# First norms of a decoder trunk: squares issued ahead, constant matmuls in TensorE's gaps, an earlier gate for the first weights

### What is the reference?

```python
def rms_norm(x, g):
    xf = x.astype(jnp.float32)
    y = xf * lax.rsqrt(jnp.mean(xf * xf, axis=-1, keepdims=True) + RMS_EPS)
    return (y * g.astype(jnp.float32)).astype(x.dtype)

def swiglu(x, w_gate, w_up, w_down):
    return (jax.nn.silu(x @ w_gate) * (x @ w_up)) @ w_down

for i in range(DEPTH):
    x = x + 0.5 * swiglu(rms_norm(x, ffn1_norm[i]), ffn1_w_gate[i], ffn1_w_up[i], ffn1_w_down[i])
    hn = rms_norm(x, mix_norm[i])
    # even layer: Conformer convolution module; odd layer: short gated convolution
    m, nb = mixer(hn)
    x = x + m
    x = x + 0.5 * swiglu(rms_norm(x, ffn2_norm[i]), ffn2_w_gate[i], ffn2_w_up[i], ffn2_w_down[i])
return rms_norm(x, final_norm), ...
```

### What was edited?

The gate of the first weight load waits for the first piece of the first x tile, not the second. `pieces_in` is split into `pieces_sq` (the squares on ScalarE) and `pieces_sum` (the matmuls with ones). `warm_up(n)` puts n matmuls of the matrix of ones into a PSUM bank that nobody reads: 5, 2, 2 and 6 behind the four pieces of the first tile, 0 and 10 behind the two pieces of the second. The squares of the third tile are issued two items ahead of their sums. The multiplications of the first three norms are emitted at once and not through the queue. Squares of the fourth and fifth tile are issued after items 5, 7, 9, 11 and not 7, 9, 10, 12, and the sum of the fourth after item 11 and not 12. In `sq_chunk` the square of the first chunk goes through the rotating buffers too, and the first add makes the accumulator from two squares. The last two chunks of the output are stored as one pair, and the two queues of the last tile's stores change places.

```diff
@@ -267,7 +267,7 @@
                 slot, ftk = self.free_slots.pop(0)
                 src, shape, _ = self.units[v]
                 dst = slot_view(slot, shape)
-                gate = [ld_x[0, 1]] if v == 0 else []
+                gate = [ld_x[0, 0]] if v == 0 else []
                 tk = P.emit("pool", (lambda e, dst=dst, src=src: e.dma_start(out=dst, in_=src)),
                             waits=[ftk] + gate, sem="w%d" % slot, amount=16)
                 self.load_tk[v] = tk
@@ -367,6 +367,19 @@
     ones_tk = P.emit("dve", lambda e: e.memset(ONES, 1.0))
     P.wait("pe", ones_tk)
 
+    def warm_up(n):
+        if n == 0:
+            return
+        (b,) = PS.get(1)
+        PS.wait_free(b)
+        w = TILES[0][1]
+        tk = None
+        for j in range(n):
+            tk = P.emit("pe", (lambda e, b=b, w=w: e.matmul(
+                psum[:, b, 0:w], ONES, ONES[:, 0:1].broadcast_to([128, w]), start=True, stop=True)),
+                sem="auto" if j == n - 1 else None)
+        PS.release(b, tk)
+
     class Norm:
         def __init__(self, gcol, final=False):
             self.gcol = gcol
@@ -377,6 +390,8 @@
             self.accb = {}
             self.add_tk = {}
             self.tail_sq = None
+            self.nsq = 0
+            self.used = {}
 
         def sq_chunk(self, ti, m, tk):
             t0, w = TILES[ti]
@@ -387,40 +402,56 @@
                 self.tail_sq = a
                 return
             nr = self.ring.shape[1] - 1
-            buf = self.ring[:, 0 if m == 0 else 1 + (m - 1) % nr, :]
+            n = self.nsq
+            self.nsq += 1
+            buf = self.ring[:, 1 + n % nr, :]
             last = m == (KC - 3 if split else KC - 1)
-            guard = acc_free[0] if m == 0 else (self.add_tk.get((ti, m - nr)) if m > nr else acc_free[0])
+            guard = self.used[n - nr] if n >= nr else acc_free[0]
             a = P.emit("act", (lambda e, m=m, t0=t0, w=w, buf=buf: e.activation(
                 out=buf[:, 0:w], in_=X[:, m, t0:t0 + w], func=AF.Square)), waits=[tk, guard, sq_free[0], sq_guard[0]])
-            self.sq[ti, m] = a
+            self.sq[ti, m] = (a, buf, n)
             if m == 0:
                 return
             acc = self.ring[:, 0, :]
+            a0, in0, n0 = self.sq[ti, m - 1]
+            if m > 1:
+                in0 = acc
             accb = self.accb.get(ti, ACCB)
             bfree = accb_free.get(ti in self.accb) if last else None
-            self.add_tk[ti, m] = P.emit("pool", (lambda e, w=w, buf=buf, acc=acc, accb=accb, last=last: e.tensor_tensor(
-                out=accb[:, 0:w] if last else acc[:, 0:w], in0=acc[:, 0:w], in1=buf[:, 0:w], op=ALU.add)),
-                waits=[self.sq[ti, 0], a, self.add_tk.get((ti, m - 1)), bfree])
+            self.add_tk[ti, m] = self.used[n] = P.emit("pool", (
+                lambda e, w=w, buf=buf, in0=in0, acc=acc, accb=accb, last=last: e.tensor_tensor(
+                    out=accb[:, 0:w] if last else acc[:, 0:w], in0=in0[:, 0:w], in1=buf[:, 0:w], op=ALU.add)),
+                waits=[a0, a, self.add_tk.get((ti, m - 1)), acc_free[0] if m == 1 else None, bfree])
+            if m == 1:
+                self.used[n0] = self.used[n]
             if last:
                 acc_free[0] = self.add_tk[ti, m]
                 self.sq[ti] = self.add_tk[ti, m]
 
-        def pieces_in(self, ti):
+        def pieces_sq(self, ti):
+            t0, w = TILES[ti]
+            n = KC // X_PIECES[ti]
+            self.sq_in = []
+            for j in range(X_PIECES[ti]):
+                c0 = j * n
+                self.sq_in.append(P.emit("act", (lambda e, t0=t0, w=w, c0=c0, n=n: e.activation(
+                    out=SQ[:, c0:c0 + n, 0:w], in_=X[:, c0:c0 + n, t0:t0 + w], func=AF.Square)),
+                    waits=[ld_x[ti, j], sq_free[0]]))
+
+        def pieces_sum(self, ti, warm):
             t0, w = TILES[ti]
             n = KC // X_PIECES[ti]
             bank = PS.stat()
             PS.wait_free(bank)
             p1 = None
-            for j in range(X_PIECES[ti]):
-                c0 = j * n
-                a = P.emit("act", (lambda e, t0=t0, w=w, c0=c0, n=n: e.activation(
-                    out=SQ[:, c0:c0 + n, 0:w], in_=X[:, c0:c0 + n, t0:t0 + w], func=AF.Square)),
-                    waits=[ld_x[ti, j], sq_free[0]])
-                P.wait("pe", a)
-                for c in range(c0, c0 + n):
-                    p1 = P.emit("pe", (lambda e, c=c, w=w, bank=bank: e.matmul(
-                        psum[:, bank, 0:w], ONES, SQ[:, c, 0:w], start=(c == 0), stop=(c == KC - 1))),
-                        sem="auto" if c == KC - 1 else None)
+            for c in range(KC):
+                if c % n == 0:
+                    P.wait("pe", self.sq_in[c // n])
+                p1 = P.emit("pe", (lambda e, c=c, w=w, bank=bank: e.matmul(
+                    psum[:, bank, 0:w], ONES, SQ[:, c, 0:w], start=(c == 0), stop=(c == KC - 1))),
+                    sem="auto" if c == KC - 1 else None)
+                if c % n == n - 1:
+                    warm_up(warm[c // n])
             sq_free[0] = p1
             self.stat[ti] = (bank, p1)
 
@@ -461,10 +492,9 @@
                 out=dst[:, c, t0:t0 + w], in0=X[:, c, t0:t0 + w], scalar=ccol(gcol + c), in1=psum[:, bank, 0:w],
                 op0=ALU.mult, op1=ALU.mult)), waits=[c_tk, self.rs_tk])
             if self.final:
-                single = ti == NT - 1 and c >= KC - 2
-                if single or c % 2 == 1:
-                    c0 = c if single else c - 1
-                    out_tks.append(P.emit("act" if ti == NT - 1 and c in (3, KC - 1) else "sp", (lambda e, c0=c0, c=c, t0=t0, w=w: e.dma_start(
+                if c % 2 == 1:
+                    c0 = c - 1
+                    out_tks.append(P.emit("act" if ti == NT - 1 and c in (1, 5) else "sp", (lambda e, c0=c0, c=c, t0=t0, w=w: e.dma_start(
                         out=ydst[:, c0:c + 1, t0:t0 + w], in_=X[:, c0:c + 1, t0:t0 + w])),
                         waits=[d], sem="out", amount=16))
             if c == KC - 1:
@@ -522,18 +552,18 @@
         nrm.ring = view(O_CB, [8, 512], F32)
         nrm.accb = {3: view(O_RS + 3072, [512], BF16)}
 
-        def norm_in(ti):
-            nrm.pieces_in(ti)
+        def norm_in(ti, warm):
+            nrm.pieces_sum(ti, warm)
             nrm.rstd(ti)
             for c in range(KC):
-                later.append((nrm, ti, c))
-
-        norm_in(0)
-        need(0)
+                nrm.apply(ti, c)
+
+        nrm.pieces_sq(0)
+        norm_in(0, (5, 2, 2, 6))
+        nrm.pieces_sq(1)
         acquire(0)
         waiting = [products(hj, 0) for hj in (0, 1)]
-        norm_in(1)
-        need(1)
+        norm_in(1, (0, 10))
         for it in waiting:
             gate(*it)
         acquire(2)
@@ -541,12 +571,14 @@
         order = [(0, 1), (1, 1), (2, 0), (3, 0), (2, 1), (3, 1)]
         order += [(hj, 2) for hj in range(4)] + [(hj, ti) for ti in range(3) for hj in (4, 5)]
         order += [(2 * jp + j, ti) for jp in range(3) for ti in (3, 4) for j in range(2)]
-        squares = {7: (3, 0), 9: (3, 4), 10: (4, 0), 12: (4, 4)}
-        sums = {12: 3, 14: 4}
+        squares = {5: (3, 0), 7: (3, 4), 9: (4, 0), 11: (4, 4)}
+        sums = {11: 3, 14: 4}
         for i, (hj, ti) in enumerate(order):
             gate(*products(hj, ti))
+            if i == 1:
+                nrm.pieces_sq(2)
             if i == 3:
-                norm_in(2)
+                norm_in(2, (0, 0))
             if i in squares:
                 tt, c0 = squares[i]
                 for c in range(c0, c0 + 4):
```

### Where does the old version spend its time?

One profiled execution on the slowest core, in us unless ns is written; L12 is line 12 of the kernel. 1 busy time (PEld: TensorE's weight loads), 2 busy tenths in 40 slices (PEclk: granted clock), 3 DMA queues, 4 the chain that ended last, 5 costly groups with the idle time before them and its releaser, 6 DMA issues.

```text
span 2378.5 us, 33574 instructions; the slowest of 8 cores (2372.1 to 2378.5 us)
## 1 busy us (share of the span) xinstructions
PE 2336.4 (98%) x14218; PEld 1293.1 (54%) x14218; DVE 937.6 (39%) x1613; ACT 576.8 (24%) x1027; POOL 442.1 (19%) x462
## 2 busy tenths in 40 slices
PE   6999999999999999999999999999999999999997
PEld 2555555555545555555555555555555555555554
DVE  2342232374577242232352423225655634224226
ACT  3401101342475101101341010113322420110123
POOL 1300000340565000000340000004200510000014
PEclk9999999999999999999999999999999999999999
DMA  9243323348402253423333334331434144234325
GB/s 210 31 56 36 45 27 36 36 58 171 81 2 36 27 54 36 44 29 36 37 41 36 40 37 51 36 38 18 56 36 37 20 52 50 33 36 49 35 25 143
DMA packets 187174, 116.44 MB, mean 49 GB/s; under 512 B 8208, under 2 KB 184496, under 8 KB 187024
## 3 DMA queue, kind: packets, MB, share of 16 engines
q0 software_dynamic: 167968, 90.66, 33.2%
q1 hardware_dynamic: 18640, 22.99, 3.6%
q10 hardware_dynamic: 416, 0.64, 0.1%
HBM read 183.29 MB, written 14.88 MB: 83 GB/s over the span
## 4 chain that ended last, share of the span: by engine, by line
PE 93%; DVE 3%; ACT 2%; DMA 1%; POOL 1%; issue 1%; DVEq 0%; SPq 0%; POOLq 0%; ACTq 0%
PE ps L590 26%; PE ps L584 26%; PE ps L629 24%; PE ps L1113 7%; PE ps L1236 2%; PE ps L756 2%; PE ps L750 2%; PE ps L997 2%; PE ps L939 2%; DVE arena L460 1%; DMA arena<-ffn_w_up 0%; PE ps L843 0%; DVE arena L881 0%; DVE arena L632 0%; ACT arena L393 0%
## 5 line engine op out<-in xcount | busy, mean ns | idle before, releaser
L584 PE MATMUL ps<-arena 128*128 128x412 bf16 (+1 forms) x3520 | 693.6, 339 | 8.4 <-DVE arena L460 8.2
L590 PE MATMUL ps<-arena 128*128 128x412 bf16 (+1 forms) x3520 | 688.9, 339 | 1.1 <-DMA arena<-ffn_w_up 1.1
L601 DVE TENSOR_TENSOR arena<-arena,ps 128x412 bf16<-128x412 f32 (+1 forms) x440 | 256.9, 584 | 930.8 <-ACT arena L599 930.7
L629 PE MATMUL ps<-arena 128*128 128x412 bf16 (+1 forms) x3520 | 618.8, 338 | 0.0
L599 ACT ACTIVATE arena<-ps 128x412 f32<-128x412 f32 (+1 forms) x440 | 226.6, 515 | 1352.7 <-PE ps L590 1352.6
L584 PEld LDWEIGHTS ps<-arena 128*128 128x128 bf16 x3520 | 344.9, 98 | 286.7 <-DVE arena L460 15.4
L590 PEld LDWEIGHTS ps<-arena 128*128 128x128 bf16 x3520 | 345.1, 98 | 272.8 <-issue 2.7
L629 PEld LDWEIGHTS ps<-arena 128*128 128x128 bf16 x3520 | 343.7, 98 | 270.5
L632 DVE SCALAR_TENSOR_TENSOR arena<-ps,arena 128x412 f32<-128x412 f32 (+1 forms) x480 | 280.4, 586 | 241.9 <-PE ps L629 241.5
L401 POOL TENSOR_TENSOR arena<-arena 128x412 f32<-128x412 f32 (+3 forms) x222 | 236.2, 1064 | 203.8 <-ACT arena L393 186.6
L460 DVE SCALAR_TENSOR_TENSOR arena<-arena,ps 128x412 bf16<-128x412 f32 (+3 forms) x280 | 170.3, 636 | 92.0 <-ACT ps L453 92.0
(11 more groups left out here) (79 smaller groups left out, 785.9 us busy)
## 6 DMA issues: line engine op xcount, KB each, us to landing
arena<-ffn_w_gate POOLq DMA_DIRECT2D x44, 512.0 KB, 8.3
arena<-ffn_w_up POOLq DMA_DIRECT2D x44, 512.0 KB, 10.4
arena<-ffn_w_down POOLq DMA_DIRECT2D x32, 512.0 KB, 8.9
yT<-arena SPq DMA_DIRECT2D x16, 412.0 KB, 4.7
arena<-ffn_w_down POOLq DMA_DIRECT2D x16, 384.0 KB, 8.2
arena<-a_w_pw POOLq DMA_DIRECT2D x12, 512.0 KB, 11.5
arena<-b_w_in POOLq DMA_DIRECT2D x12, 512.0 KB, 9.3
vb<-arena SPq DMA_DIRECT2D x8, 512.0 KB, 5.5
```

The costliest lines, as they stand in the source:

```text
L584: P.emit("pe", (lambda e, k=k, jj=jj, t0=t0, w=w, bg=bg, wgv=wgv: e.matmul(psum[:, bg, 0:w], wgv[:, k, jj * 128:(jj + 1) * 128], XN[:, k, ...
L590: pk = P.emit("pe", (lambda e, k=k, jj=jj, t0=t0, w=w, bu=bu, wuv=wuv: e.matmul(psum[:, bu, 0:w], wuv[:, k, jj * 128:(jj + 1) * 128], XN[: ...
L601: dd = P.emit("dve", (lambda e, s=s, w=w, bu=bu, hj=hj, t0=t0: e.tensor_tensor(out=HB[:, hj, t0:t0 + w], in0=ST[:, s, 0:w], in1=psum[:, bu ...
L629: pk = P.emit("pe", (lambda e, jj=jj, mm=mm, t0=t0, w=w, b=b, wdv=wdv, n=n: e.matmul(psum[:, b, 0:w], wdv[:, jj, mm * 128:(mm + 1) * 128], ...
```

### How long did it take before?

| what | value |
|---|---|
| median of 3 runs | 2380.83 us (2380.26 to 2380.9) |
| profiled execution, time | 2380.29 us |
| profiled execution, span of the slowest core | 2378.5 us |
| spans of the 8 cores | 2372.1 to 2378.5 us |
| TensorE matmul busy | 2336.4 us (98%) |
| ScalarE busy | 576.8 us (24%) |
| VectorE busy | 937.6 us (39%) |
| GpSimd busy | 442.1 us (19%) |
| TensorE share of the chain that ended last | 93% |

### Faster or slower?

Run time stayed within half a per cent, down by 0.39%.

| kernel | median of all | executions compared |
|---|---|---|
| before | 2380.86 us | 2379.74 to 2380.9 |
| after | 2371.31 us | 2370.39 to 2371.93 |

By these medians the change makes the kernel 9.5 us faster; by the ratio, 0.9961 with an interval of 0.9945 to 0.9977, it is 9.3 us. The profiled execution's slowest core fell from a span of 2378.5 to 2369.5 us, and the mean of the eight cores from 2376.1 to 2368.6 us.

A forecast was written before the change was run, and what follows sets the result against it. TensorE, busy 98% of the span, was taken as the bound, with gains in the first 100 us. Terms 1.5 + 2 + 1 + 4 + 0.5 made 9 us, less 1 for contention: 8 us, 2372.8 us, range 2368.5 to 2377.0.

The forecast's parts named there:

- The third tile's squares: Third tile's norm: squares issued two items ahead leave the chain, saving 3 us plus about 1 us of slow products behind.
- The ring: Rotating buffers holding squares until GpSimd has added them: claimed off the main path, within half a microsecond.
- The first weights asked for sooner: Kernel opening: early gate asks for the first weight pair about 3 us sooner; sharing DMA engines leaves 1 to 2 us.
- Constant matmuls in the first tile: First tile: constants keep TensorE at its faster level, about 4 us, of which waiting for the second tile's x may take half.
- Ten constant matmuls before the second tile: Gap before the second tile's norm: cost no path, may save another 2 us unless the clock falls anyway; summed as 1.
- Tiles four and five: Squares of the fourth and fifth tiles issued earlier: may give 1 us.
- The last stores: Output stores at the kernel's end: claimed off the main path, within half a microsecond.
- Contention: Deduction of 1 us from the summed gain; the early weight load shares DMA engines with the first x tile's last pieces.

### Why was the prediction right in its sum and wrong in its parts?

The prediction said 2372.8 us with a range of 2368.5 to 2377.0; the kernel took 2371.31 us. The main cause of the measured 9.5 us is the order of ScalarE's work around two norms, not the opening: on average over the cores the third tile's squares gave 3.95 us, and the new ring gave 2.76 us in the first mixer and took 1.17 us at the end. With the early gate and the constant matmuls taken out again, the kernel still ran at 2371.0 and 2371.9 us, about 8.0 us under the kernel before; with those two alone it took 2377.5 us, a ratio of 0.9991. Point by point:

**The third tile's squares (predicted 3 us and 1 us of slow products behind them): right.** Squares that ScalarE starts only after TensorE has run dry stand on the path with their full time. Issued two items earlier they left it: the stretch from the sixth to the tenth Silu (each item ends with a Silu; this one holds the third tile's norm) fell from 17.01 to 13.06 us on average over the cores, and with this part alone to 13.56 us and a ratio of 0.9986.

**The ring (predicted off the main path, within half a microsecond): wrong, and the second-largest term.** The step that failed is the placing of the ring: the prediction looked for gains in the first 100 us alone, since TensorE is busy 98% of the span, and put the ring off the path without saying why. A square sits in front of Ln and Exp in ScalarE's list, and in the last product of the first mixer the first square of a tile waited 1.29 us for the accumulator. The wait went through Ln, Exp, the multiplication and the update to TensorE, which stood 3.06 us, and on seven of eight cores its granted clock then fell for the products behind (to 0.54 on core 5). With the first square in a rotating buffer TensorE stood 1.65 us and the clock stayed at 1.00 on all cores: 2.76 us in that stretch, about half of it the wait and half the clock. The ring alone gave the same (34.83 to 32.07 us). The page of before has the sign, 4.7 us of idle time in front of that stage's products, ended by VectorE:

```profile
L939 PE MATMUL ps<-arena 128*128 128x412 bf16 (+1 forms) x320 | 59.9, 344 | 4.7 <-DVE arena L945 4.7
```

**The ring's price at the end: not foreseen.** In the final norm the ring has three buffers. The first square used to take the accumulator as a fourth place; now the fourth square waits 0.80 us for an add, and Ln waits behind it. The last stage, from the last Silu to the last update, takes 1.17 us longer, and 1.18 us with the ring alone.

**The first weights asked for sooner (predicted about 3 us sooner, worth 1 to 2 us, as they share the DMA engines): about 1 us in the opening, the low end; not separated in the time.** The pair was issued 2.3 us sooner on average (6.4 for 8.7 us), the first up products began 0.9 us sooner and the last x of the second tile was squared 1.2 us sooner. Not all of the 2.3 us arrived: the first packet of the weights' queue moved 1.1 us sooner (9.64 for 10.76 us), and the last x of the first tile was squared 0.5 us later (11.10 for 10.61 us). With the late gate put back into the new kernel the second tile's last square came 1.0 us later and the kernel took 2372.4 us; but with the constant matmuls out as well, the late gate cost nothing that can be measured (2371.0 and 2371.9 us against 2371.7). The Trainium skill ("DMA: Bandwidth & Descriptors", Queues, rings and completion order) says that each DMA engine goes round between its queues packet by packet. The trace fits this without showing the turns: on core 5 the earlier load took 13.08 us to land, not 10.81.

**Constant matmuls in the first tile (predicted 2 us): wrong.** They did lift the pace: on core 5 the last of them ran at the fast rate at 14 us. But TensorE then stood 2.7 us until the gate weights landed, the granted clock was 0.70 from 15 to 20 us and 0.50 from 20 to 25 us, and the up products took the same 2.93 us. The constants do not decide it: the first eight up products were fast (1.2 us from the first start to the eighth, not 2.4) on four of eight cores of the new kernel, on one with the late gate put back, on two of the kernel before, and on four with neither constants nor early gate. Without the constants the first tile's last product starts 0.1 us later. The failed step is to price the slower level without asking what TensorE waits for next; why some cores run these products fast and others don't stays open.

**Ten constant matmuls before the second tile (counted as 1 us): right on average.** They bridge the wait for the norm, and the stretch from the first to the fourth Silu fell from 9.63 to 8.64 us; without any constants it is 9.49 us. But the products after them are paced 0.55 us apart by VectorE, and only four of eight cores kept the fast level through them. The time of the whole kernel without constants, 2371.7 us, does not differ measurably. Part of the gain is lost again: between the last Silu of the first feed-forward block and the middle of the mixer's last product the three kernels with constants took 0.3 to 0.7 us longer (274.46 to 274.66 us) than the others (273.93 to 274.11), for a reason that is not known.

**Tiles four and five (predicted up to 1 us): right.** Their stretch fell from 44.40 to 43.65 us in every kernel with the moved squares. **The last stores: no effect.** From the last multiplication to the end of the span it took 4.85 to 5.39 us with the old stores and 4.95 to 5.61 with the new, by kernel.

**Contention (1 us taken off): small.** The first norm's first multiplication came 0.3 us later (13.98 for 13.71 us), as in every kernel with the early gate; the rest is in the gate's term above. So the close hit owes something to luck: the sum held 2 us too much for the first tile's clock, and 1.8 us too little for the ring and tiles four and five together (0.5 us counted, 2.76 - 1.17 + 0.75 = 2.3 us measured).

The parts add up in the main: the third tile's squares alone gave 3.3 us, the ring alone 1.9 and gate and constants alone 2.1. With the 0.75 us of tiles four and five and the 0.5 us of the third tile's multiplications, which no run has by itself, that is 8.55 us; the rest of the 9.5 lies within the intervals.

Open: in the two profiled executions the mean over the cores gained 7.5 us and the slowest core 9.0. The cores' opening waits differ by some microseconds from execution to execution, since x arrives at other times, and no run separates this from the change.

### What carries over to other kernels?

An engine that is mostly idle can still hold the critical one: read what stands behind a waiting instruction in its list, not its busy share, and look for such waits in every stage that calls the changed helper. Let the first result of a round go into a buffer of its own and not into the accumulator of the round before; but count the places, since giving up the accumulator as a buffer cost 1.2 us where the ring had three. Before filling a gap with idle matmuls, look what TensorE waits for next: where it then stood 2.7 us for a load, as on core 5 here, the faster level was lost before it was used.

### What did the hardware show that was not expected?

In the kernel before, the granted clock reads 1.00 in the windows up to 25 us although eight products of 412 columns took 2.93 us there, as they do at 0.50: in this trace the column is not to be trusted ahead of its first recorded change, and the mean time of one product tells the level (1.39 us for eight at 2.4 GHz, 2.75 to 2.93 at 1.2). The Trainium skill ("TensorE: Matmul & The Clock Gate", What's actually happening) says that half rate is the state at rest and that activity lifts it; the products' times agree, the column there doesn't.

The same idle time in the same place of the mixer can end either way. Behind about 3.05 us the granted clock fell on 16 of 24 cores of the three profiles with the old ring (seven, six and three of eight); behind 1.65 us it fell on none of the 40 cores of the five profiles with the new one. And with the same ten constant matmuls in front of the same paced products, four cores of one execution kept 1.00 and four did not, so a bridge of this kind is no certainty.
